# A decoder trunk: two more buffers for the sample's loads and another pace for its steps

### What is the reference?

```python
def _cross_attn(h, k, v, wq, wo):
    n, t, _ = h.shape
    q = (h @ wq).reshape(n, t, X_HEADS, X_HEAD_DIM)
    s = jnp.einsum('nthd,nmhd->nhtm', q, k).astype(jnp.float32) * (X_HEAD_DIM ** -0.5)
    a = jax.nn.softmax(s, axis=-1).astype(v.dtype)
    o = jnp.einsum('nhtm,nmhd->nthd', a, v).reshape(n, t, D_MODEL)
    return o @ wo

# in each of the two layers, behind the mixer
        h = _rmsnorm(x, W['norm_x'][layer])
        x = x + _cross_attn(h, mem_k[layer], mem_v[layer], W['wq_x'][layer], W['wo_x'][layer])
        h = _rmsnorm(x, W['norm_ffn'][layer])
        x = x + _swiglu(h, W['w_gate'][layer], W['w_up'][layer], W['w_down'][layer])
```

### What does the change do?

The tiles KT and VT become buffers 9 and 10 of the sample's loads, the order in which loads share buffers is new, and the loads into them wait for the last fold of G (buffer 9) or of VW (buffer 10). The sample's steps are 3, 3 and 5 in blocks 3 to 5 and 2 in each block from 6 to 17; before they were 2, 4, then 2 in blocks 5 to 14 and 3 in blocks 15 to 17. The number of all steps is the same. The FFN's first weights go into the queue after two more V loads. To make room among the semaphores, two small loads share one with their neighbours. In layer 0's mixer, VectorE's add of the second tile is no longer put between the pools, but ahead of the norm of the fourth tile as a whole.

```diff
--- before.py
+++ after.py
@@ -34,7 +34,7 @@
 
 
 def steps_of(b):
-    return (0, 0, 0, 2, 4)[b] if b < 5 else 2 if b < 15 else 3
+    return (0, 0, 0, 3, 3, 5)[b] if b < 6 else 2
 
 
 def mixer_part(b):
@@ -46,12 +46,12 @@
 
 
 CACHE_BUF = {
-    ("o", 0): 8, ("o", 1): 7, ("q", 0): 0, ("q", 1): 1, ("q", 2): 2, ("o", 2): 3, ("o", 3): 4, ("q", 3): 0,
-    ("k", 0): 1, ("k", 1): 2, ("k", 2): 5, ("k", 3): 6, ("k", 4): 0, ("k", 5): 7, ("k", 6): 8, ("k", 7): 3,
-    ("k", 8): 4, ("k", 9): 1, ("k", 10): 2, ("k", 11): 5, ("k", 12): 6, ("k", 13): 0, ("k", 14): 7, ("k", 15): 8,
-    ("v", 0): 5, ("v", 1): 6, ("v", 2): 1, ("v", 3): 2, ("v", 4): 0, ("v", 5): 7, ("v", 6): 8, ("v", 7): 1,
-    ("v", 8): 2, ("v", 9): 0, ("v", 10): 1, ("v", 11): 2, ("v", 12): 0, ("v", 13): 1, ("v", 14): 2, ("v", 15): 0,
-    ("w", 0): 1, ("w", 1): 2, ("w", 2): 0, ("w", 3): 1,
+    ("o", 0): 8, ("o", 1): 7, ("q", 0): 0, ("q", 1): 1, ("q", 2): 2, ("o", 2): 3, ("o", 3): 4, ("q", 3): 9,
+    ("k", 0): 5, ("k", 1): 6, ("k", 2): 0, ("k", 3): 1, ("k", 4): 2, ("k", 5): 8, ("k", 6): 7, ("k", 7): 3,
+    ("k", 8): 4, ("k", 9): 9, ("k", 10): 10, ("k", 11): 0, ("k", 12): 1, ("k", 13): 2, ("k", 14): 8, ("k", 15): 7,
+    ("v", 0): 5, ("v", 1): 6, ("v", 2): 9, ("v", 3): 10, ("v", 4): 0, ("v", 5): 1, ("v", 6): 2, ("v", 7): 8,
+    ("v", 8): 7, ("v", 9): 9, ("v", 10): 10, ("v", 11): 0, ("v", 12): 1, ("v", 13): 2, ("v", 14): 9, ("v", 15): 10,
+    ("w", 0): 0, ("w", 1): 1, ("w", 2): 2, ("w", 3): 9,
 }
 CACHE = list(CACHE_BUF)
 
@@ -80,9 +80,9 @@
 
 SEMS = [
 
-    "d_prm", "d_w4", "d_mem", "d_wsf", "d_bs", "d_poolw", "d_hist", "d_x0", "d_x1", "d_x2", "d_x3", "d_xt1", "d_xt2", "d_xt3", "d_xsmp",
+    "d_prm", "d_mem", "d_wsf", "d_poolw", "d_hist", "d_x0", "d_x1", "d_x2", "d_x3", "d_xt1", "d_xt2", "d_xt3", "d_xsmp",
     "d_win0", "d_win0a", "d_win1", "d_win2", "d_win3", "d_wout", "d_kvw0", "d_kvw1", "d_stg0", "d_stg1", "d_z40", "d_z41", "d_zp0", "d_zp1", "d_mem1", "d_kvq0", "d_kvq1", "d_stg2", "d_qb0", "d_qb1",
-    "d_kv0", "d_kv1", "d_kv2", "d_kv3", "d_kv4", "d_kv5", "d_kv6", "d_kv7", "d_kv8", "d_gu0", "d_gu1", "d_dn0", "d_dn1", "d_oc", "d_od0", "d_od1", "d_wodd", "d_gc",
+    "d_kv0", "d_kv1", "d_kv2", "d_kv3", "d_kv4", "d_kv5", "d_kv6", "d_kv7", "d_kv8", "d_kv9", "d_kv10", "d_gu0", "d_gu1", "d_dn0", "d_dn1", "d_oc", "d_od0", "d_od1", "d_wodd", "d_gc",
     "d_otok", "d_ov0", "d_y", "d_ylast", "d_odd",
 
     "p_const", "p_wsf",
@@ -355,6 +355,10 @@
         CB = [[(W, 30720), (W, 34816), (W, 22528)] + [(hA, 16384 - 16384 * l + 4096 * i) for i in range(4)] + [(slots, 16384), (slots, 20480)] for l in range(2)]
         KV = [[av(r, o, [128, 2, D], BF16) for r, o in CB[l]] for l in range(2)]
         KTs = [[av(r, o, [128, 8, 256], BF16) for r, o in CB[l]] for l in range(2)]
+        for l in range(2):
+            for done in (KT, VT):
+                KTs[l].append(done[:, :, :])
+                KV[l].append(done[:, :, :].rearrange("p (c a) b -> p c (a b)", c=2))
         Pm = av(W, 38976, [128, 2, 4, 256], BF16)
         qm = av(W, 38976, [128, 8, 256], BF16)
         q_tm = av(W, 38976, [NS, D], BF16)
@@ -462,7 +466,7 @@
             p.wait_ge("v_vp1", 7)
             p.wait_ge("d_stg2", 7)
             e.dma_start(out=wsf, in_=ws_t[:, :, :]).then_inc(*T.land("d_wsf", 0))
-            e.dma_start(out=bsF, in_=bs_c[0].rearrange("h i -> (h i)").partition_broadcast(128)).then_inc(*T.land("d_bs", 0))
+            e.dma_start(out=bsF, in_=bs_c[0].rearrange("h i -> (h i)").partition_broadcast(128)).then_inc(*T.land("d_wsf", 1))
             p.wait_ge("m_u", (0, len(UNITS) - 1, S))
             e.dma_start(out=gC, in_=ln_c_g[0].partition_broadcast(128)).then_inc(*T.land("d_gc", 0))
             e.dma_start(out=bC, in_=ln_c_b[0].partition_broadcast(128)).then_inc(*T.land("d_gc", 1))
@@ -614,6 +618,10 @@
             before = cache_before(kind, n)
             if before is not None:
                 p.wait_ge(*cache_read(l, *before))
+            elif r == 9:
+                p.wait_ge("m_gf", (l, 3, 3))
+            elif r == 10:
+                p.wait_ge("m_vw", (l, 3, 3))
             elif r in (3, 4) and l == 0:
                 p.wait_ge("a_lny", (3, 3))
             elif r >= 3:
@@ -653,13 +661,13 @@
             pool_cache(p, l, "q", 3)
             for n in range(NS):
                 pool_cache(p, l, "k", n)
-            for n in range(7):
+            for n in range(9):
                 pool_cache(p, l, "v", n)
             pool_gu(p, l, 0)
-            for n in range(7, 13):
+            for n in range(9, 12):
                 pool_cache(p, l, "v", n)
             pool_gu(p, l, 1)
-            for n in range(13, NS):
+            for n in range(12, NS):
                 pool_cache(p, l, "v", n)
             pool_dn(p, l, 0)
             for n in range(4):
@@ -670,7 +678,7 @@
             if u == 0:
                 p.wait_ge("m_s", (l, 3, 3, 1))
             if u == 1:
-                p.wait_ge("m_so", (l, 6))
+                p.wait_ge("m_so", (l, 8))
             if u >= 2:
                 p.wait_ge("m_u", (l, u - 2, S))
             for j, w in enumerate((w_gate, w_up)):
@@ -689,7 +697,7 @@
         def pool_ffn(p, l):
             for u in range(2, len(UNITS)):
                 if l == 0 and u == LAST:
-                    p.wait_ge("d_wsf", 0)
+                    p.wait_ge("d_wsf", 1)
                     p.e.affine_select(out=wsf, in_=wsf, pattern=[[0, 4], [1, 128]], compare_op=ALU.is_ge, fill=0.0, base=0,
                                       channel_multiplier=-1).then_inc(*T.tick("p_wsf", 0))
                 if l == 0 and u in (4, 5, 6):
@@ -1296,7 +1304,7 @@
         def act_prog(p):
             e = p.e
             p.norm = p.norm_s = None
-            e.dma_start(out=w4, in_=w4_in[:, :]).then_inc(*T.land("d_w4", 0))
+            e.dma_start(out=w4, in_=w4_in[:, :]).then_inc(*T.land("d_prm", "w4"))
             e.dma_start(out=prm[:], in_=prm_in[:, :]).then_inc(*T.land("d_prm", 0))
             act_sq(p, "mix0", S)
             for s in range(4):
@@ -1828,7 +1836,7 @@
 
             p.wait_ge("v_const", "m3")
             e.tensor_copy(out=row01, in_=mask32[:, 0:2]).then_inc(*T.tick("v_const", "r01"))
-            p.wait_ge("d_w4", 0)
+            p.wait_ge("d_prm", 0)
             e.tensor_tensor(out=CW, in0=w4.unsqueeze(2).to_broadcast([128, 128, 32]), in1=mask32.unsqueeze(1).to_broadcast([128, 128, 32]),
                             op=ALU.mult).then_inc(*T.tick("v_prm", "CW"))
             p.wait_ge("d_prm", 0)
@@ -1848,8 +1856,7 @@
             dve_kv(p, 0, 0)
             dve_kv(p, 0, 1)
             for t in (1, 2):
-                if t == 1:
-                    dve_out(p, "m0", 0)
+                dve_out(p, "m0", t - 1)
                 if t == 2:
                     dve_ln_sample_var(p, "a", aS[3])
                 dve_h(p, "mix0", t + 1)
@@ -1876,7 +1883,7 @@
             dve_attn(p, 0)
             dve_ffn(p, 0)
 
-            p.wait_ge("d_bs", 0)
+            p.wait_ge("d_wsf", 1)
             p.wait_ge("m_u", (0, len(UNITS) - 1, S))
 
             e.tensor_copy(out=bsH, in_=bsF).then_inc(*T.tick("v_const", "bsH"))
@@ -2013,8 +2020,8 @@
                 p.wait_ge("v_zh", (t, "out"))
             for g in (range(1, 4) if t else (3,)):
                 dve_pool(p, t, g)
-                if t >= 2:
-                    dve_out(p, "m0", t - 1, ((0, 2), (2, 4), (4, 8))[g - 1])
+                if t == 3:
+                    dve_out(p, "m0", 2, ((0, 2), (2, 4), (4, 8))[g - 1])
             e.tensor_copy(out=zbH[:], in_=zb[:, :, 512:527]).then_inc(*T.tick("v_zbh", t))
 
         def dve_lnvar(p, t):
```

### Where does the old version spend its time?

One profiled execution on the slowest core, in us unless ns is written; L12 is line 12 of the kernel. 1 busy time (PEld: TensorE's weight loads), 2 busy tenths in 40 slices (PEclk: granted clock), 3 DMA queues, 4 the chain that ended last, 5 costly groups with the idle time before them and its releaser, 6 DMA issues.

```text
span 1763.8 us, 28937 instructions; the slowest of 8 cores (1751.0 to 1763.8 us)
## 1 busy us (share of the span) xinstructions
PE 1707.4 (97%) x10964; PEld 826.5 (47%) x10964; DVE 843.6 (48%) x1480; ACT 557.5 (32%) x971; POOL 165.2 (9%) x263
## 2 busy tenths in 40 slices
PE   6898999999999999999999999999999999999997
PEld 2454454444445455444444445444444444444444
DVE  4555666564432422332487775656445224134246
ACT  3764766544111011011212214555431110110144
POOL 2322212011101000000100000110100000000000
PEclk9999999999999999999999999999999999999998
DMA  9984478868464614420630003695947122231013
GB/s 186 207 157 111 110 110 123 139 111 132 62 95 75 105 19 78 72 37 1 108 49 3 1 1 55 90 172 99 146 82 108 27 32 51 37 42 31 1 50 143
DMA packets 108805, 143.59 MB, mean 81 GB/s; under 512 B 7248, under 2 KB 78544, under 8 KB 107232
## 3 DMA queue, kind: packets, MB, share of 16 engines
q0 software_dynamic: 93552, 116.76, 42.1%
q1 hardware_dynamic: 13152, 22.45, 4.2%
q10 hardware_dynamic: 1968, 2.54, 0.4%
HBM read 226.84 MB, written 14.58 MB: 137 GB/s over the span
## 4 chain that ended last, share of the span: by engine, by line
PE 86%; DMA 7%; ACT 3%; DVE 2%; issue 1%; POOL 1%; SPq 0%; DVEq 0%; ACTq 0%; POOLq 0%
PE pb L711 84%; DMA xT<-x_t 2%; DMA W<-cv 2%; DMA xT<-wk_x 1%; DMA W<-wq_x 1%; PE pb L995 1%; ACT hA L1413 1%; DMA xT<-wv_x 1%; PE pb L1082 0%; DVE xT L1973 0%; PE pb L1104 0%; ACT W L1522 0%; SPq L504 0%; DMA W<-W 0%; PE pb L1292 0%
## 5 line engine op out<-in xcount | busy, mean ns | idle before, releaser
L711 PE MATMUL pb<-hA,slots 128*128 128x512 bf16 x3920 | 857.2, 379 | 1.4 <-DVE hA L1930 0.7
L711 PEld LDWEIGHTS pb<-hA,slots 128*128 128x128 bf16 x3920 | 380.9, 98 | 456.7 <-issue 6.0
L711 PE MATMUL pb<-W,slots 128*128 128x512 bf16 (+2 forms) x1760 | 364.7, 367 | 0.4 <-DVE W L2261 0.4
L2261 DVE TENSOR_TENSOR W<-W,pb 128x512 bf16<-128x512 f32 x168 | 115.5, 688 | 456.9 <-PE pb L711 428.3
L1688 ACT ACTIVATE W<-pb 128x512 f32<-128x512 f32 x168 | 100.2, 597 | 649.6 <-PE pb L711 649.5
L711 PEld LDWEIGHTS pb<-W,slots 128*128 128x128 bf16 x1760 | 166.8, 98 | 186.2 <-issue 0.6
L2282 DVE TENSOR_TENSOR xT<-xT,pb 128x512 f32<-128x512 f32 x248 | 169.1, 686 | 109.4 <-PE pb L711 109.4
L711 PE MATMUL pb<-slots,hA 128*128 128x512 bf16 x640 | 145.8, 382 | 0.6 <-ACT sm L1435 0.3
L1930 DVE SCALAR_TENSOR_TENSOR hA<-xT,prm,W 128x512 bf16<-128x512 f32 x128 | 87.7, 746 | 45.1 <-ACT W L1429 45.1
L1973 DVE TENSOR_TENSOR xT<-xT,pb 128x512 f32<-128x512 f32 x128 | 83.6, 682 | 44.8 <-PE pb L711 44.5
L711 PEld LDWEIGHTS pb<-slots,hA 128*128 128x128 bf16 x640 | 61.0, 98 | 74.4 <-issue 7.2
(11 more groups left out here) (279 smaller groups left out, 1245.8 us busy)
## 6 DMA issues: line engine op xcount, KB each, us to landing
W<-cv POOLq DMA_DIRECT2D x24, 512.0 KB, 10.5
slots<-w_gate POOLq DMA_DIRECT2D x12, 768.0 KB, 10.1
slots<-w_up POOLq DMA_DIRECT2D x12, 768.0 KB, 13.8
slots<-w_down POOLq DMA_DIRECT2D x6, 1536.0 KB, 22.2
y_t<-xT SPq DMA_DIRECT2D x7, 1024.0 KB, 3.9
W<-ckt POOLq DMA_DIRECT2D x12, 512.0 KB, 17.2
hA<-ckt POOLq DMA_DIRECT2D x12, 512.0 KB, 22.1
xT<-x_t POOLq DMA_DIRECT2D x5, 1024.0 KB, 17.4
```

Of the source, the lines that this page charges most:

```text
L711: inst = p.e.matmul(out, lhsT=l, rhs=r, start=start and i == 0, stop=stop and i == n - 1)
L2261: p.e.tensor_tensor(out=act[:, f - g_first(g), t, :], in0=silu_buf(p, l), in1=bk(("u", l, f, t))[:, :], op=ALU.mult).then_inc(*T.tick("v_a ...
```

### What were the times without the change?

| | before |
|---|---|
| median of 3 runs | 1762.93 us (1762.84 to 1763.31) |
| the profiled execution's own time | 1765.31 us |
| its span on the slowest core (core 6) | 1763.8 us |
| spans of the eight cores | 1751.0 to 1763.8 us |
| TensorE busy | 1707.4 us, 97% |
| VectorE busy | 843.6 us, 48% |
| ScalarE busy | 557.5 us, 32% |
| granted TensorE clock, mean of core 6 | 0.992 |
| attention with its sample steps, layer 0 | about 239 to 451 us |
| attention with its sample steps, layer 1 | about 1125 to 1315 us |

### What did the forecast say?

TensorE, busy for 97% of the span, was taken as the bound, with time lost only where it stands still; 1762.9 - 11.4 - 5.5 + 19.4 + 2 = 1767.4 us, so 1767, range 1753 to 1776 us.

### Did it help?

Slower: a run takes 1.3% more time than it did.

| | before | after |
|---|---|---|
| median of 4 runs | 1762.88 us (1760.69 to 1763.31) | 1785.93 us (1780.12 to 1787.46) |
| ratio to before | | 1.0126, 95% interval 1.0112 to 1.0140 |
| the profiled execution's own time | 1765.31 us | 1787.06 us |
| span of its slowest core | 1763.8 us (core 6) | 1785.1 us (core 2) |
| spans of the eight cores | 1751.0 to 1763.8 us | 1760.5 to 1785.1 us |

The change makes the kernel 23 us slower; 1767 us were forecast, with 1776 us as the upper bound.

A forecast was written before the change was run, and what follows sets the result against it.

The forecast's parts named there:

- the gain from the two new buffers: Waits for the sample's V loads and query weights, 8.0 us, and slow matmuls behind, 3.4 us, nearly all go: 11.4 us.
- the handover of the sample's softmax: Blocks twelve and thirteen: VectorE's steps and TensorE's use of them coincide, costing about 9.7 us a layer, 19.4 us in both.
- The two handover waits in each layer: TensorE waits for VectorE's step behind the FFN norm, 4.0 us in block twelve, and behind add and norm, 3.0 us in thirteen.
- The cost of a slow stretch: After idleness eight matmuls of 128x512 take 3.56 us for 1.89: 1.7 us each, one to two a layer at the handovers.
- The wait for query weights: TensorE's 2.1 us in two waits for the sample's query weights, counted among the 8.0 us of waits that nearly all go.
- Five K's in block five: Five K's taken in block five meet a full queue in layer 1: roughly 2 us more.
- Moving layer 0's second residual add behind the sample's convolution: The convolution starts some 5 us sooner; waits of 2.58 and 3.15 us with their slow matmuls shrink: about 5.5 us back.

### Why the prediction missed the size

The forecast was slower, 1767 us; it came out 1785.93 us. The direction and the main cause were right. What failed is one step, the gain from the two new buffers: 11.4 us were counted on and 2.4 us came. Smaller misses in the same direction are the waits for K, the slow matmuls and a wait that was not foreseen.

The main cause of the slowdown is the handover of the sample's softmax, 21 us by the trace and 20 to 22 us by experiment. The new pace put VectorE's normalise step and TensorE's transpose into one block, and VectorE's spread step and the first V product into the next. VectorE comes to its step only behind the block's residual adds and FFN norm, so TensorE, the busiest engine, stands still: 4.0 and 3.0 us in layer 0, 3.9 and 3.0 us in layer 1 on the slowest core. Slow matmuls behind the waits cost 5.4 us in layer 0 (sixteen in 6.37 and in 6.29 us, for 3.62) and 1.7 us in layer 1 (5.30 us, and 3.63 us behind the second wait). That is 21 us. Moving one single step from block 17 to block 11, which parts the pairs again and leaves the loads' order, the buffers and the early pace alone, brought the time from 1785.93 to 1764.32 us. It also takes each V product up to one block sooner, which moved the waits for V by 0.5 us.

Point by point:

- The two handover waits in each layer were forecast at 4.0 and 3.0 us and measured 4.0 (3.9 in layer 1) and 3.0 us. With the slow matmuls behind them the whole term was 19.4 us in the sum and about 21 us in the trace.
- The cost of a slow stretch was taken as 1.7 us, one to two of them in a layer. It measured 2.8, 2.7, 1.7 and 0 us; the sum of the four, 7.1 us, is near the 5.4 us that the sum held. Behind the two waits of layer 0 the granted clock was 0.60 and 0.63, and 1.00 in the dense stretch after; behind the second wait of layer 1 it stayed at 1.00 (1240 to 1245 us), and nothing was lost there. Of TensorE's clock the Trainium skill, "TensorE: Matmul & The Clock Gate", section "What's actually happening", says that "the default state is throttled, and activity releases the throttle". The trace agrees with that in layer 0.
- The step that failed was "Two more buffers let nearly all of this go": the waits for V loads and query weights, 8.0 us, and 3.4 us of slow matmuls behind them. The waits that the buffers and their new order could end did end: the kernel before stood 1.35 and 2.02 us at V products 7 and 8 of layer 0, the changed one not at all. But the change also moved V load 12 behind the FFN's second pair of weights and let these go only at V product 8, the last of block 17, where it was 6. V 12 had a free buffer, but GpSimd issues its loads in order, so it stood behind weights that were still waiting. V 12 was issued at 391.1 us though its buffer was free at 382.1 (layer 0), and landed 14.5 us after its issue. TensorE waited 2.5 us in layer 0 and 4.2 us in layer 1 for it, then 0.3 us more each time, and thirty-one matmuls behind took 7.81 and 8.02 us for 7.08: 9 us together. With V 12 and V 13 put ahead of these weights that wait was gone and the time was 8 us less (ratio to before 1.0082 for 1.0126). The Trainium skill, "DMA: Bandwidth & Descriptors", section "Anatomy of one DMA — SWDGE (gpsimd) path", says that any wait on a semaphore "happens on the issuing sequencer before dispatch". The chain of waits agrees with this: the weights' issue, then V 12's, then the landing.
- The wait for query weights was to go too. It did in layer 0; in layer 1 it was 0.5 us on the slowest core and still 2.6 us on the slowest core when this step, the V loads and the K's were all mended. The early pace asks for the third quarter one block sooner, and with the old pace put back there was no such wait on the slowest core.
- Five K's in block five were put at 2 us for layer 1. They measured 3.5 us of waiting and 1.7 us of slow matmuls on the slowest core. Taking them over three blocks, with the step and the V loads mended too, removed the wait from the trace, but the time moved by only 0.09%, which the intervals don't resolve. So the term is seen in the trace and not shown in the time.
- Moving layer 0's second residual add behind the sample's convolution was put at 5.5 us back. Alone in the kernel before it made 1756.74 us of 1763.13, 6.4 us: the two waits of 2.58 and 3.15 us became one of 1.22 us, and eight matmuls took 1.89 us for 3.56. This term was right.
- Not foreseen: in block 5 TensorE waits for ScalarE's copy of VW, 1.5 us in layer 0 and 1.4 us in layer 1, where the slowest core of the kernel before had 0.7 us and none (other cores of it up to 1.1 us). With the old pace put back it was 1.1 us in each. What sets it wasn't tried.

Summed again with the measured terms: 1762.9 - 6.4 (add) + 21 (handovers) + 5.2 (K) - 11.4 + 9 (V loads) + 2.2 (ScalarE) = 1782.5 us. The 3.4 us to the median stay open; the old pace gave back 28 to 30 us where about 27 us of these terms hang on it (handovers, K and 0.7 us of the wait for ScalarE), so part of the rest may hang on it too. The two merged semaphores were not tried alone: VectorE's first large product starts at 8.56 us for 4.09, but the norm that needs VectorE next, at 17.86 for 17.65 us, so little can hang on it.

The old pace with all the rest of the change gave 1755.74 us, the moved add alone 1756.74 us. So the two buffers, with the new order of loads, bought nothing that can be measured: they ended waits at V products 7 and 8, and the new order brought one at V 12, 3.8 us in layer 0 with the old pace. With V 12 and V 13 ahead of the weights and the step moved, no V wait was left and the ratio to before was 0.9956, no better than the moved add alone (0.9961) within the intervals. The buffers at the old pace with V 12 ahead of the weights, and the new pace in the old buffers, were not tried.

### What carries over to other kernels?

When steps of several engines are spread over blocks by a count, look for each producer and consumer pair that a new pace puts into one block: the consumer then waits for everything that stands ahead of the producer in its engine's program, and that can be read off the old timeline to a tenth of a microsecond before anything is built. A buffer that is free doesn't help a load that stands in the program behind an issue still waiting for a later event; when a change reorders a queue, look through the new order for such waits first. And when a change has three parts, price each: here one part gained 6 us, one nothing that could be measured, and one lost 28 to 30 us.

### What did the runs show of the hardware?

The price of a wait of TensorE isn't a constant. Behind 2.98 us of idleness in layer 0 sixteen matmuls of 128x512 took 6.29 us; behind 2.97 us in layer 1 the same took 3.63 us, and behind 4.03 and 3.87 us they took 6.37 and 5.30 us. A single wait of 3 to 4 us thus cost between nothing and 2.8 us beside itself. A V load of half a megabyte that came with little else in the queue landed 5.9 us after its issue in the kernel before (the four into the tile hA, median); behind two loads of the FFN's weights it took 14.5 us, with the DMA engines at 170 GB/s between 402 and 407 us.
